# One stage from output projection to combining, one-hot job lists, and a group norm on 16 rows

**Trace summary.** One profiled execution on the slowest core, in us unless ns is written; L12 is line 12 of the kernel. 1 busy time (PEld: TensorE's weight loads), 2 busy tenths in 40 slices (PEclk: granted clock), 3 DMA queues, 4 the chain that ended last, 5 costly groups with the idle time before them and its releaser, 6 DMA issues. The chain is left out here.

```text
span 2677.1 us, 40791 instructions
## 1 busy us (share of the span) xinstructions
PE 2178.6 (81%) x16260; PEld 1433.2 (54%) x16260; DVE 949.9 (35%) x1992; ACT 540.6 (20%) x1169; POOL 561.6 (21%) x571
## 2 busy tenths in 40 slices
PE   4999889957549999494778997699999786499994
PEld 3778789836523333384766665354544475233333
DVE  4436367572312122203223664333433413121223
ACT  1321123210101111000103553233343201011110
POOL 0014123210033332100002332433330000333322
PEclk7999999968769999696687998799999886699996
DMA  2232210012539996224110001545264525399962
GB/s 66 67 99 63 101 71 27 12 36 63 188 111 376 378 374 242 100 63 121 40 36 7 1 2 40 188 143 172 95 216 143 178 63 183 116 377 371 376 246 100
DMA packets 183220, 378.20 MB, mean 141 GB/s; under 512 B 51717, under 2 KB 115749, under 8 KB 157038
## 3 DMA queue, kind: packets, MB, share of 16 engines
q1 hardware_dynamic: 137118, 320.50, 32.9%
q0 software_dynamic: 38656, 50.83, 5.8%
q10 hardware_dynamic: 7264, 4.36, 0.6%
HBM read 467.78 MB, written 48.01 MB: 193 GB/s over the span
## 5 line engine op out<-in xcount | busy, mean ns | idle before, releaser
L1798 PE MATMUL banks<-slots,work 128*64 128x512 f32 x1536 | 343.4, 600 | 1.0 <-DMA slots<-in_moe_wup,overflow_weight_rows 0.9
L382 PE MATMUL banks<-slots,work 128*128 128x260 f32 x1152 | 260.5, 390 | 4.6 <-DMA work<-in_nsa_wo 1.4
L2783 PE MATMUL banks<-slots 128*128 128x508 f32 x512 | 242.8, 599 | 17.5 <-ACT slots L2877 17.5
L382 PEld LDWEIGHTS banks<-slots,work 128*128 128x128 f32 x1152 | 223.5, 194 | 41.2 <-issue 5.7
L1798 PEld LDWEIGHTS banks<-slots,work 128*64 128x64 f32 x1536 | 106.3, 138 | 204.4 <-issue 202.1
L2877 DVE COPY slots<-banks 64x256 f32<-64x256 f32 x256 | 108.0, 422 | 209.9 <-PE banks L2723 207.3
L1824 PE MATMUL banks<-slots,work 128*64 128x512 f32 x768 | 175.3, 598 | 3.6 <-DVE work L1876 3.6
L2694 POOL DMA_INDIRECT slots<-in_cache_kv,work x128 | 129.6, 1012 | 219.1 <-PE banks L2723 168.0
L580 PE MATMUL banks<-slots,work 128*128 128x260 f32 x768 | 173.8, 385 | 0.0
L580 PEld LDWEIGHTS banks<-slots,work 128*128 128x128 f32 x768 | 144.5, 190 | 28.0 <-issue 6.6
L2877 ACT COPY slots<-banks 64x256 f32<-64x256 f32 x256 | 93.9, 367 | 230.2 <-PE banks L2723 228.0
(11 more groups left out here) (454 smaller groups left out, 3310.1 us busy)
## 6 DMA issues: line engine op xcount, KB each, us to landing
slots<-in_moe_wgate SPq DMA_DIRECT2D x32, 2048.0 KB
slots<-in_moe_wup SPq DMA_DIRECT2D x32, 2048.0 KB
slots<-in_moe_wdown SPq DMA_DIRECT2D x32, 2048.0 KB
slots<-in_cache_kv SPq DMA_DIRECT2D x128, 256.0 KB, 3.1
slots<-expert_result_rows SPq DMA_DIRECT2D x8, 1024.0 KB, 9.5
slots<-o_sample_win SPq DMA_DIRECT2D x8, 1024.0 KB, 14.3
o_sample_win<-in_cache_win SPq DMA_DIRECT2D x1, 8176.0 KB
work<-in_w_kv SPq DMA_DIRECT2D x12, 512.0 KB, 4.0
```

Source lines behind the costliest of these rows:

```text
L382: last = nc.tensor.matmul(c.pair[u][0:out_rows, s, :], ring[u][:, k, :], x[:, k, HALF * s:HALF * s + HALF], start=(k == 0), stop=(k == kt ...
L1798: last = mm(c.bank[v][SEAT * j:SEAT * j + SEAT, :], xt[v][:, k, SEAT * j:SEAT * j + SEAT], weights.gate_up_of[2 * s + j][:, k], start=(k = ...
L2783: last = mm(H[v][:, 0:KVH * NCMP_S], s.w1[:, v, j, :], s.xt[v][:, :, j % 8, j // 8:j // 8 + NCMP_S], start=(j == 0), stop=(j == 15))
```

**Starting point.**

| what | value |
|---|---|
| time, median of 3 runs | 2672.84 us (2655.78 to 2675.53) |
| the profiled execution | 2678.84 us, its span 2677.1 us |
| TensorE matmul busy | 2178.6 us, 81% of the span |
| VectorE busy | 949.9 us, 35% |
| ScalarE busy | 540.6 us, 20% |
| GpSimd busy | 561.6 us, 21% |
| moved by DMA | 378.20 MB, mean 141 GB/s |
| mean granted TensorE clock | 0.888 of full speed |

**Reference program.**

```python
# end of the RWKV mixer: norm of each head's 64 rows, bonus, gate, projection
o = ((o - mean) * lax.rsqrt(var + RW_GN_EPS)).reshape(B, T, D) * gn_w + gn_b
o = (o + bonus.reshape(B, T, D))
return (o * g) @ w_o, s_T
...
# per layer
h = h + y
h = h + hmoe(rmsnorm(h, ln_ffn), w_rg, b_rg, w_re, b_re, w_gate, w_up, w_down)
...
# hmoe: group by argmax, two experts of the group by top-k, then
hid = silu(x @ w_gate[e]) * (x @ w_up[e])
y = y + comb[:, e] * (hid @ w_down[e])
```

**Patch.** The stage that stores the state is merged into the group norm. There the mean is taken off by one product with a centring matrix; the variances of all 16 heads are summed into 16 rows, whose root and reciprocal are taken once; a product spreads them back over the tiles. For each layer, projection, RMS norm, routing, experts and combining become one stage. After each projected tile TensorE also turns it to token rows (scaled by the norm's gain, by products with a diagonal matrix), and adds up the router's logits and the sum of squares; the logits are scaled by the norm afterwards, and the rows' own factor is applied inside the experts (ScalarE's scale and a factor in the gate product). The lists of jobs come from ten products of one-hot matrices instead of DRAM. The first weights of the experts are loaded during the projection.

Added lines and what stands around them, cut to the core; the functions that they replace are printed above:

```diff
+def rwkv_finish(c):
...
+            sp.wait_ge(state_moved, 2)
+            sp.dma_start(io["o_prompt_wkv"][0, 0].rearrange("h i j -> i h j"),
+                         state_rows.rearrange("i (h j) -> i h j", j=HD)).then_inc(state_out, 16)
...
             for k in range(KT + 1):
...
+                    for s in range(2):
+                        last = nc.tensor.matmul(c.pair[k % 2][:, s, :], centre, o[:, k, HALF * s:HALF * s + HALF],
...
+                    pe.wait_ge(squared, j + 1)
+                    for s in range(2):
+                        last = nc.tensor.matmul(c.pair[2][0:NH, s, :], head_rows[:, 14 - 2 * j:30 - 2 * j],
+                                                squares[j % 2][:, HALF * s:HALF * s + HALF],
+                                                start=(j == 0), stop=(j == KT - 1))
+                    last.then_inc(variance if j == KT - 1 else summed, 1)
...
+            pe.wait_ge(inverted, 1)
+            for k in range(KT):
...
+                for s in range(2):
+                    last = nc.tensor.matmul(c.pair[k % 2][:, s, :], spread[:, P * k:P * k + P],
+                                            deviation[:, HALF * s:HALF * s + HALF], start=True, stop=True)
+                last.then_inc(spread_full, 1)
...
+                nc.scalar.activation(halves(squares[k % 2]), c.pair[k % 2], ACT.Square).then_inc(squared, 1)
+            act.wait_ge(bounded, 1)
+            nc.scalar.activation(deviation, deviation, ACT.Sqrt).then_inc(rooted, 1)
...
+            nc.vector.scalar_tensor_tensor(centre, c.headones, -1.0 / HD, c.ident, ALU.mult, ALU.add).then_inc(ready, 1)
...
+            for k in range(KT):
+                dve.wait_ge(squared, k + 1)
+                nc.vector.tensor_tensor(halves(gated[:, k, :]), c.pair[k % 2], halves(g[:, k, :]),
+                                        ALU.mult).then_inc(gated_ready, 1)
+            dve.wait_ge(variance, 1)
+            nc.vector.tensor_scalar(halves(deviation), c.pair[2][0:NH], 1.0 / HD, GN_EPS, ALU.mult,
+                                    ALU.add).then_inc(bounded, 1)
+            dve.wait_ge(rooted, 1)
+            nc.vector.reciprocal(deviation, deviation).then_inc(inverted, 1)
...
+                nc.vector.scalar_tensor_tensor(halves(out[:, k, :]), halves(gated[:, k, :]), c.vec("lnw", k),
+                                               c.pair[k % 2], ALU.mult, ALU.mult).then_inc(spread_taken, 1)
...
+def mixture(c, layer, src, out_weight):
...
+            wv = out_weight.rearrange("(k p) n -> p k n", p=P)
+            for m in range(2):
+                sp.dma_start(ring[m], wv[:, :, P * m:P * m + P]).then_inc(ready[m], 16)
...
+            weights.load_gate_up(sp, 0)
+            weights.load_down(sp, 0)
+            sp.wait_ge(projected, KT)
+            weights.load_gate_up(sp, 1)
+            weights.load_down(sp, 1)
...
+            def tile(m):
+                pe.wait_ge(ready[m % 4], 16 * (m // 4 + 1))
...
+                if m >= 2:
+                    pe.wait_ge(added, m - 1)
+                for k in range(KT):
+                    for s in range(2):
+                        last = mm(c.pair[m % 2][:, s, :], ring[m % 4][:, k, :], src[:, k, HALF * s:HALF * s + HALF],
+                                  start=(k == 0), stop=(k == KT - 1))
+                last.then_inc(projected, 1)
...
+            def sums_and_rows(m):
+                pe.wait_ge(added, m + 1)
...
+                for n in range(TT):
+                    last = mm(c.bank[6 + m % 2][:, P * n:P * n + P], h[:, m, P * n:P * n + P], diagonal[:, m, :],
+                              start=True, stop=True)
+                last.then_inc(rows_turned, 1)
+                for s in range(2):
+                    mm(c.pair[2][0:64, s, :], wr[:, m, :], h[:, m, HALF * s:HALF * s + HALF],
+                       start=(m == 0), stop=(m == KT - 1), skip_group_check=True)
+                pe.wait_ge(squared, m + 1)
+                for s in range(2):
+                    last = mm(c.pair[2][64:96, s, :], c.ones[:, 0:32], squares[m % 2][:, HALF * s:HALF * s + HALF],
+                              start=(m == 0), stop=(m == KT - 1), skip_group_check=True)
+                last.then_inc(logits if m == KT - 1 else summed, 1)
...
+            for m in range(KT):
+                tile(m)
+                if m >= 1:
+                    sums_and_rows(m - 1)
+            sums_and_rows(KT - 1)
...
+            pe.wait_ge(logits_out, 1)
+            for n in range(NTILE):
+                m = P if n < TT else NB
+                last = tr(c.bank[2][0:m, 96 * n:96 * n + 96], sums_sb[:, P * n:P * n + m], c.ident[0:96, 0:96])
+            last.then_inc(turned_sums, 1)
...
+            mm(c.bank[3][:, 0:NTILE * E], before, both.rearrange("p n e -> p (n e)"), start=True, stop=False)
+            mm(c.bank[3][:, 0:NTILE * E], c.ones, earlier.rearrange("p n e -> p (n e)"),
+               start=False, stop=True).then_inc(counted, 1)
+            for x in range(2 * NTILE):
+                m = P if x % NTILE < TT else NB
+                pe.wait_ge(seats_ready, x + 1)
+                last = mm(c.bank[5][:, 0:4 * PAIRS], place_for[0:m, x, :], value_for[0:m, x].rearrange("p w j -> p (w j)"),
+                          start=(x == 0), stop=(x == 2 * NTILE - 1))
+            last.then_inc(listed, 1)
...
+                nc.scalar.activation(squares[m % 2], h[:, m, :], ACT.Square).then_inc(squared, 1)
+                move_rows(m)
...
+            act.dma_start(c.token_rows[0:TP].rearrange("(n p) e -> p n e", p=P), rows[:, 0:TT]).then_inc(rows_stored, 16)
...
+            for k in range(KT):
+                ts(diagonal[:, k, :], c.ident, c.vec(gain, k), None, ALU.mult)
...
+            for m in range(KT):
+                dve.wait_ge(projected, m + 1)
+                tt(halves(h[:, m, :]), halves(h[:, m, :]), c.pair[m % 2], ALU.add).then_inc(added, 1)
...
+            tt(pair_for, iota[:, 0:PAIRS].unsqueeze(1).to_broadcast([P, 2 * NTILE, PAIRS]), pairs_of, ALU.is_equal)
...
+            for w in range(4):
+                tt(value_for[:, :, w, :], pair_for, flat_values[:, :, w:w + 1].to_broadcast([P, 2 * NTILE, PAIRS]), ALU.mult)
+            flat_seats = seat_of.rearrange("p a n -> p (a n)")
+            for x in range(2 * NTILE):
+                ts(place_for[:, x, :], iota, flat_seats[:, x:x + 1], None, ALU.is_equal).then_inc(seats_ready, 1)
...
+            dve.wait_ge(listed, 1)
+            for w in range(2):
+                out = c.bank[5][:, PAIRS * w:PAIRS * w + PAIRS]
+                ts(blank, out, 0.0, float(1 << 20), ALU.is_equal, ALU.mult)
+                dve.drain()
+                stt(blank, out, -1.0, blank, ALU.add, ALU.add)
...
+            dve.drain().then_inc(lists_ready, 1)
...
     rwkv_finish(c)
+    mixture(c, 0, c.slot(3), io["rw_wo"][0, :, :])
```

More of the change, by code:

```diff
@@ L129, in build_constants @@
     put("overid", np.tile(np.arange(OVER)[None, :], (P, 1)))
+    put("iota", np.tile(np.arange(P)[None, :], (P, 1)))
     put("headrow", np.arange(30)[None, :] == 14 + i // HD)
@@ L407, in copy_to @@
     return evacuate
[L410 to L425, removed]
 def transpose_out(c, name, src, cols, stores):
@@ L1289, in _ @@
             for k in range(KT):
[L1290 to L1333, removed]
+                last = nc.tensor.transpose(c.bank[6 + k // 4][0:HD, P * (k % 4):P * (k % 4) + P], Z[:, k, :], c.ident)
+            last.then_inc(state_turned, 1)
+            pe.wait_ge(ready, 1)
+            pe.wait_ge(tables_in, 32)
             for k in range(KT + 1):
@@ L1437, in pick_down @@
             self.pick(self.down[4 + j], self.down_rows, 2 * (q // 3) + j, self.down_loaded[2])
-def route(c, layer, weights):
+def mixture(c, layer, src, out_weight):
     nc, io = c.nc, c.io
-    x = c.slot(1)
-    NTILE, NL, NG, EG = TT + 1, 36, 4, 8
+    weights = ExpertWeights(c, layer)
+    h, gain = c.slot(0), f"ffn{layer}"
+    NTILE, NL, NG, EG, FT = TT + 1, 36, 4, 8, FE // P
     MORE = NT // SEAT
-    wr = c.work[:, 0:KT * NL].rearrange("p (k n) -> p k n", n=NL)
-    bias = c.work[0:1, 300:300 + NL]
-    at = [400]
+    ring = [c.work[:, D * u:D * u + D].rearrange("p (k n) -> p k n", n=P) for u in range(4)]
+    diagonal = c.work[:, 4096:5120].rearrange("p (k n) -> p k n", n=P)
+    place_for = c.work[:, 2048:3328].rearrange("p (x n) -> p x n", n=P)
+    value_for = c.work[:, 3328:4288].rearrange("p (x w j) -> p x w j", w=4, j=PAIRS)
+    pair_for = c.work[:, 4288:4528].rearrange("p (x j) -> p x j", j=PAIRS)
+    at = [5120]
     def area(*shape):
@@ L1470, in route @@
     limits, past, owner, beyond = area(MORE), area(E, MORE), area(OVER), area(OVER)
[L1471 to L1479, removed]
-    wide = lambda a, n: a.to_broadcast([P, NTILE, n])
@@ L1700, in experts @@
-def experts(c, layer, weights):
-    nc, io = c.nc, c.io
-    FT = FE // P
-    at = [0]
+    row, seat_of, pair_of, blank = area(2, NTILE), area(2, NTILE), area(2, NTILE), area(PAIRS)
```

(234 more changed lines are left out.)

412 lines of the change are left out of this document (122 added, 290 removed).

**After the run.** The edit saved 3.5% of the run time.

The changed kernel takes 2575.93 us (median of 4 runs, 2569.9 to 2577.11) against 2668.3 us before (4 runs, 2655.78 to 2675.53): a ratio of 0.9654, 95% interval 0.9611 to 0.9697, so 81 to 104 us faster. The profiled execution took 2569.9 us, its span is 2568.1 us, and its mean granted TensorE clock 0.914 instead of 0.888.

A forecast was written before the change was run, and what follows sets the result against it. The prediction took the path to run through all stages, each ending at a barrier; gains of 28 (norm), 82 (chain, both layers) and 2 (combine) sum to 112, so 2561 us, 8 times in 10 between 2530 and 2598.

The forecast's parts named there:

- the expert stage keeps its length: Expert stage, once per layer: 303.5 us, keeps its work, so the change pays by letting it begin earlier.
- The norm: Group norm with the state's output, 70.2 us: fewer reciprocals gain 23.8, the store beside it some 4, about 28 in all.
- The chain to the first gather: From the projection's start to the first gather: 117 us against 158, a gain of 41 per layer, 82 for both.
- 5 until weights land: Start of the projection in each layer: 5 us estimated until weights land.
- The projection with its additions: Joint projection per layer: 56.4 us of projection plus 21 for turns and sums beside the tiles, 77 together.
- 1,552 columns per tile: Beside each projected tile: four turns of 128 columns and four sums of 260, against the tile's 4,160; 37% more, 21 us.
- The routing: From logits to the gather: 34 us expected against 47.3; some 24 go, about 11 for one-hots and scaling come.
- The combining: Stage turns at the combine: a gain of 2 us for both layers.
- The way to end slower: Joint projection: waits between tiles hold TensorE at 1.2 GHz, 77 becomes 155 us, about 2717 in all; slower by over 1%: 0.03.

**Why the prediction was right in direction and range, and too high in its largest term.**

**The main cause.** The expert stages, 302 us each, begin earlier. From the start of the projection's stage to the first gather of tokens, the kernel now takes 124.1 and 125.4 us in its two layers instead of 157.9 and 158.7: 67 us of the 101 that the touched stretches gained in the traces. The group norm with the state's output, 41.3 instead of 71.5 us, gives another 30. Both were taken apart on the chip. With the old norm alone put back, that stretch is at 70.9 us again and the kernel takes 2595.91 us against 2575.93. With the lists through DRAM put back inside the joined stage, the stretches to the first gather are 140.7 and 140.1 us and the kernel takes 2598.29. So of 33 us per layer about half (16.6 and 14.7) hangs on the one-hot lists: some 9 us of it in the making of the lists, and 6 to 7 at the stage's start, where that run's store of blank lists holds up the router's tables; no run puts this store elsewhere. The other half (157.9 to 140.7) comes from joining the stages. The traces before and after place the 33.8 us of layer 0 thus: 18.2 up to the copy of the logits (110.6 to 92.5 us), 3.0 from there to the row numbers (22.7 to 19.7) and 12.6 from these to the gather (24.5 to 11.9). In the first part the RMS norm's stage of 18.6 us goes, and so do the router's own load and its logits, which ran in a stretch with a granted clock of 0.54, while the projection's stage grows; no run takes these apart.

**What is not the cause.** One is loading the first experts' weights during the projection: with these loads behind it, the first gather came after 124.4 us and the kernel took 2569.07. The other is doing the router's sums and the turning of the token rows beside the tiles: with all of them behind the projection it came after 124.3 us, and the time was 2574.46.

**That the expert stage keeps its length** was right: 302.6 and 302.7 us before from first gather to last scatter, 302.3 in both after, at a DMA share of 0.81 as before. What is saved ahead of it therefore reaches the end in full.

**The norm, 28 us forecast,** measured 30.2. The forecast took 23.8 for one reciprocal in place of eight and some 4 for storing the state beside the norm. By the traces, 3.7 us of the gain lie between the state's turn and the norm's first product (6.4 us before, 2.6 after) and 26.5 in the norm itself (65.2 to 38.7), which now has one reciprocal of 3.39 us; no run takes these two apart.

**The chain to the first gather, 41 us per layer forecast,** measured 33.8 and 33.3. This is the term that was mis-sized, at its start and in its middle; the mechanism, a shorter chain ahead of an expert stage that keeps its length, was right. The start, "5 until weights land", measured 7.8: the first product waited for the router's tables, which were not in the sum. The projection with its additions, 77 in the sum, measured 83.2. The additions, turning each tile to token rows and adding up the router's sums, took 3.1 us per tile and not 2.6: the tiles are 10.1 us apart instead of 7.0. The sum had priced their 1,552 columns per tile like the 4,160 of the tile's own products; they took 2.0 ns each and not 1.7. And after the wait the first tile ran its first 4.5 us, from 591.2 to 595.7, at a granted clock of 0.50. With the wait put behind the first tile, the projection started after 5.3 and 4.0 us, the stretch fell to 121.7 and 119.2 us and the time to 2560.21. One tile, its additions and the next tile in the timeline of the changed kernel:

```profile
610.53 7.28 PE L1605 MATMUL banks<-slots,work 128*128 128x260 f32 x32
617.65 1.05 PE L1616 MATMUL banks<-work,slots 128*128 128x128 f32 x8
618.63 1.09 PE L1620 MATMUL banks<-slots 128*64 128x260 f32 x4
619.66 1.06 PE L1624 MATMUL banks<-slots,base_constants 128*32 128x260 f32 x4
620.65 7.28 PE L1605 MATMUL banks<-slots,work 128*128 128x260 f32 x32
```

The routing, 34 in the sum, measured 33.1 (674.4 to 707.5); the lists within it took 11.9 us from the row numbers to the gather instead of 24.5.

**The combining, 2 us forecast for both layers,** measured 1.8 and 1.3, 3.1 together, but not by the mechanism assumed, a stage turn that goes. The first addition comes 9.1 us sooner, and the turn of the stage behind the combining, 0.3 us before, takes 6.8: the turn was moved and not saved. With the combining in a stage of its own the times to the first addition and from there to the next norm went back to 15.4 and 14.5 us in place of 6.9 and 21.3, and the kernel took 2576.04.

**The sum.** 112 us were forecast, the touched stretches gained 101, and the timed medians differ by 92 (81 to 104). The time is 15 us above the forecast of 2561 and inside its range.

**The way to end slower,** TensorE held at 1.2 GHz through the joined projection, which was to turn a gain of 41 us per layer into a loss of 37, did not occur: after the first part of the first tile the granted clock is 1.00 with TensorE busy throughout (busy times by stretch of the changed kernel):

```profile
591.20:595.70 4.50, 4.50 (x12) 3.53 (x11) 0.92 (x6) 0.00 (x0) 0.00 (x0) 0.50 0.92 219
...
600.70:674.40 73.70, 73.70 (x362) 57.18 (x362) 5.57 (x8) 9.07 (x16) 1.84 (x2) 1.00 0.37 139
```

**What to carry to other kernels.**

Where stages follow one another at barriers, time saved ahead of a stage that is bound by its own work reaches the end in full, so add up the chain to its first instruction, and put every load that the first product waits for into that sum. Products placed between other products of the same engine are not hidden: here they cost the same behind the tiles as between them. Price small products by rows of their own kind: here a column of the additions took 2.0 ns where one of the projection took 1.7. Judge an edit by its own stretch of the trace when untouched stretches move by 8 and 13 us from trace to trace, as they did here.

**What the hardware showed that was not expected.**

A small store can hold up large loads. In the run with the lists through DRAM, the blank lists are 48 KB, but their queue carried 3,088 packets for one such store, and beside it SyncE's issue of two weight loads took 6.76 us instead of 1.37 (in layer 1 4.22 instead of 1.02), and the router's tables arrived 6.9 us later (5.9 in layer 1). This agrees with the Trainium skill, "DMA: Bandwidth & Descriptors", section "Issuing engines are not separate DMA queues", by which transfers that different engines start run on the same DMA engines and interleave. The kernel before issued the same store, with as many packets, beside its router's loads, where its first product for the logits began 12.1 us after the stage's first load; no run took the store away there.

The turn of a stage in which GpSimd issued the expert stage's indirect transfers takes 6.8 to 8.3 us in either place (6.8 us idle after the joined stage; with the combining apart, the first load of result rows is issued at 1025.0, 10.5 us after the last scatter, and 2.1 after it where no turn lies between), while the turn behind the old combining took 0.3. What GpSimd does in that time the trace does not show, so the mechanism stays open.

The first tile of the projection ran in 7.28 us when it followed the warm-up after 0.62 us of idle time, and in 9.12 us after 1.87, with a mean granted clock of 1.00 and 0.79 (2.4 GHz throughout against part of it at 1.2 GHz). The kernel before shows both outcomes too: its projection followed the warm-up after 1.30 us in layer 0, and its first 7.2 us ran at 1.00; in layer 1 it followed after 1.40 us, and its first 4.0 us ran at 0.50. Idle times so close do not show what decides, so that stays open. The Trainium skill, "TensorE: Matmul & The Clock Gate", section "What's actually happening", says that the throttled state is the default and activity releases it; the traces agree in that the warm-ups ran at 0.50 and the long runs of products behind them at 1.00.
